# The first weight stream multiplies x times the norm weight; the token factor is put on when its sums leave PSUM

## The diff under test

"kvc" multiplies x times the norm weight (`x_split_hi`, `x_split_lo`, new `multiply_x`) and no longer waits for the token factor; VectorE multiplies the factor in as it takes the sums out of PSUM (`kvc_evac`, which ScalarE's copy did before). x is loaded and turned by feature halves: the first half of the features of all tokens, then weight chunk 0, then the second half; the second half is turned between the two halves of chunk 0. The fully normed operand, which "qa" and later streams need, is made from the residual beside "kvc" (`h1_scale` into new buffers `H1`, `h1_hi` and `h1_lo`) and takes the operand buffers' place as "kvc" has read them. The load of the parameter rows moves behind chunk 4, and turning them (`raw_x`), on TensorE and on VectorE, from the end of "kvc" to the end of "qa". Four semaphores of GpSimd become one counter (`pool_built`), which is left out of the diff below.

```diff
@@ -62,7 +62,7 @@
 SEED = 3
-FILL = 4
+FILL = 6
 
@@ -197,7 +200,9 @@
         xnat = ar(14336, 2, D)
-        hnat = ar(0, 2, D)
+        sq_out = ar(2048, 4, 1024)
+
+        H1 = [ar(at, 4, S1) for at in (0, 1024, 7168, 8192)]
         NGR = ar(18432, P)
@@ -513,8 +518,11 @@
 
-        def h1_psum(g):
-            return ps[:, 2 * g:2 * g + 2, :].rearrange("p b (a n) -> p (b a) n", a=2)
+        X_BANK = (4, 6, 2, 4)
+        X_PARTS = [(tt, half) for half in range(2) for tt in range(2)]
+
+        def x_psum(g):
+            return ps[:, X_BANK[g]:X_BANK[g] + 2, :].rearrange("p b (a n) -> p (b a) n", a=2)
 
@@ -572,11 +580,15 @@
             nc.sync.dma_start(NGR[0:DT], A["norm_g"].rearrange("a (t n) -> (a t) n", t=DT)).then_inc(S("norm_g_landed"), 16)
-            for part in range(4):
-                tt, cols = part // 2, slice(1024 * (part % 2), 1024 * (part % 2) + 1024)
-                nc.sync.dma_start(xnat[:, tt, cols], A["x"][0, P * tt:P * tt + P, cols]).then_inc(S(f"x_landed_{part}"), 16)
+            def load_x(half):
+                for tt in range(2):
+                    cols = slice(1024 * half, 1024 * half + 1024)
+                    nc.sync.dma_start(xnat[:, tt, cols], A["x"][0, P * tt:P * tt + P, cols]).then_inc(S(f"x_landed_{2 * half + tt}"), 16)
+
+            load_x(0)
+
             def load_params(i):
-                if i != 1:
+                if i != 0:
                     return
@@ -591,8 +603,9 @@
 
-            load_stream(sp_eng, "kvc", between=load_params)
-            for n in ("qa", "qb", "kvs"):
+            load_stream(sp_eng, "kvc", between=lambda i: load_x(1) if i == 0 else None)
+            load_stream(sp_eng, "qa", between=load_params)
+            for n in ("qb", "kvs"):
                 load_stream(sp_eng, n)
@@ -716,7 +729,8 @@
 
-            pool.wait_ge(S("xT_copied"), 7)
+            pool.wait_ge(S("xT_copied"), 4)
+            pool.wait_ge(S("x_diag"), 4)
             dci = dc_i.bitcast(mybir.dt.int32).rearrange("p (a n) -> p a n", a=2)
@@ -865,31 +879,51 @@
 
-            for part in range(4):
-                tt, cols = part // 2, slice(1024 * (part % 2), 1024 * (part % 2) + 1024)
+            def x_square(part):
+                tt, half = X_PARTS[part]
                 act.wait_ge(S(f"x_landed_{part}"), 16)
-                nc.scalar.activation(hnat[:, tt, cols], xnat[:, tt, cols], ACT.Square, scale=D ** -0.5,
-                                     accum_out=ms[:, part:part + 1]).then_inc(S("x_squared"), 1)
-                if part % 2 == 1:
-                    act.wait_ge(S("factor_ms"), tt + 1)
-                    nc.scalar.activation(ms[:, 6 + tt:7 + tt], ms[:, 4 + tt:5 + tt], ACT.Sqrt).then_inc(S("factor_rt"), 1)
+                nc.scalar.activation(sq_out[:, part, :], xnat[:, tt, 1024 * half:1024 * half + 1024], ACT.Square, scale=D ** -0.5,
+                                     accum_out=ms[:, 2 * half + tt:2 * half + tt + 1]).then_inc(S("x_squared"), 1)
+
+            def x_split_hi(g_):
+                act.wait_ge(S("xT_copied"), g_ + 1)
+                for t in range(4 * g_, 4 * g_ + 4):
+                    nc.scalar.activation(MH[:, t, 0:S1], RES[:, t, META:T2], ACT.Copy, scale=GC[:, t:t + 1]).then_inc(S("xh_ready"), 1)
+
+            x_square(0)
+            act.wait_ge(S("x_diag"), 1)
+            x_split_hi(0)
             split_hi(act, 0, 0)
+            x_split_hi(1)
+            split_hi(act, 0, 1)
+            for part in range(1, 4):
+                x_square(part)
+            x_split_hi(2)
+            act.wait_ge(S("factor_ms"), 1)
+            nc.scalar.activation(ms[:, 6:8], ms[:, 4:6], ACT.Sqrt).then_inc(S("factor_rt"), 2)
+            split_hi(act, 1, 0)
+            x_split_hi(3)
+            split_hi(act, 1, 1)
 
...
 
-            for g_ in range(4):
+            def h1_hi(g_):
                 act.wait_ge(src_ready, g_ + 1)
-                nc.scalar.activation(op(MH, S1)(g_), h1_psum(g_), ACT.Copy).then_inc(mh_ready, 1)
-                if g_ == 0:
-                    split_hi(act, 0, 1)
-                if g_ == 2:
-                    split_hi(act, 1, 0)
-            split_hi(act, 1, 1)
-
-            side("kvc", copy_to(qkvT[:, 8:12], ACT.Copy, S1))
+                act.wait_ge(half_done, 6 if g_ < 2 else 8)
+                nc.scalar.activation(op(MH, S1)(g_), H1[g_], ACT.Copy).then_inc(mh_ready, 1)
+
+            def h1_early(i):
+                if i == 3:
+                    h1_hi(0)
+                    h1_hi(1)
+
+            side("kvc", pre=h1_early)
+            h1_hi(2)
+            h1_hi(3)
+            act.wait_ge(acc_free, ST["qa"].p0)
             side("qa", copy_to(qkvT[:, 0:4], ACT.Copy, S1, scale=HD ** -0.5))
@@ -1381,55 +1415,61 @@
                 dve.sem_inc(S(n), SEED)
-            def raw_copy(g_, lo, n):
-                V.tensor_copy(RES[:, 4 * g_:4 * g_ + 4, META + lo:META + lo + n], h1_psum(g_)[:, :, lo:lo + n]).then_inc(S("xT_copied"), 1)
+            def raw_copy(g_):
+                dve.wait_ge(S("h1_psum"), g_ + 2)
+                V.tensor_copy(RES[:, 4 * g_:4 * g_ + 4, META:T2], x_psum(g_)).then_inc(S("xT_copied"), 1)
+
+            def x_split_lo(g_):
+                for t in range(4 * g_, 4 * g_ + 4):
+                    dve.wait_ge(S("xh_ready"), t + 1)
+                    V.scalar_tensor_tensor(out=ML[:, t, 0:S1], in0=RES[:, t, META:T2], scalar=GC[:, t:t + 1], in1=MH[:, t, 0:S1].bitcast(F),
+                                           op0=ALU.mult, op1=ALU.subtract).then_inc(S("xl_ready"), 1)
 
...
                 for t in range(4 * g_, 4 * g_ + 4):
-                    o = h1_psum(g_)[:, t % 4, :]
-                    ins = V.scalar_tensor_tensor(out=o, in0=o, scalar=GC[:, t:t + 1], in1=rstd[:, 0:S1], op0=ALU.mult, op1=ALU.mult)
+                    ins = V.scalar_tensor_tensor(out=H1[g_][:, t % 4, :], in0=RES[:, t, META:T2], scalar=GC[:, t:t + 1], in1=rstd[:, 0:S1],
+                                                 op0=ALU.mult, op1=ALU.mult)
                 ins.then_inc(src_ready, 1)
...
                 dve.wait_ge(mh_ready, g_ + 1)
-                V.tensor_tensor(op(ML, S1)(g_), h1_psum(g_), op(MH, S1)(g_).bitcast(F), ALU.subtract).then_inc(ml_ready, 1)
-
-            def x_factor(tt):
-                dve.wait_ge(S("x_squared"), 2 * tt + 2)
-                V.scalar_tensor_tensor(out=ms[:, 4 + tt:5 + tt], in0=ms[:, 2 * tt:2 * tt + 1], scalar=EPS1, in1=ms[:, 2 * tt + 1:2 * tt + 2],
-                                       op0=ALU.add, op1=ALU.add).then_inc(S("factor_ms"), 1)
-
-            def x_diag(tt):
-                dve.wait_ge(S("factor_rt"), tt + 1)
-                v.do(V.reciprocal(ms[:, 8 + tt:9 + tt], ms[:, 6 + tt:7 + tt]))
-                v.sync()
+                V.tensor_tensor(op(ML, S1)(g_), H1[g_], op(MH, S1)(g_).bitcast(F), ALU.subtract).then_inc(ml_ready, 1)
+
+            dve.wait_ge(S("h1_psum"), 1)
+            V.tensor_copy(GC, ps[:, 0, 0:DT]).then_inc(S("x_diag"), 1)
+            raw_copy(0)
+            raw_copy(1)
+            dve.wait_ge(S("x_diag"), 1)
+            dve.wait_ge(S("xT_copied"), 2)
+            x_split_lo(0)
+            x_split_lo(1)
+            raw_copy(2)
+            raw_copy(3)
+            dve.wait_ge(S("x_squared"), 4)
+            V.scalar_tensor_tensor(out=ms[:, 4:6], in0=ms[:, 0:2], scalar=EPS1, in1=ms[:, 2:4], op0=ALU.add, op1=ALU.add) \
+                .then_inc(S("factor_ms"), 2)
+            dve.wait_ge(S("xT_copied"), 4)
+            x_split_lo(2)
+            dve.wait_ge(S("factor_rt"), 2)
+            v.do(V.reciprocal(ms[:, 8:10], ms[:, 6:8]))
+            v.sync()
+            for tt in range(2):
                 V.tensor_scalar(DG[:, tt], ident[:, :], ms[:, 8 + tt:9 + tt], None, ALU.mult).then_inc(S("x_diag"), 1)
-
-            dve.wait_ge(S("h1_psum"), 1)
-            V.tensor_copy(GC, ps[:, 7, S1:S1 + DT]).then_inc(S("x_diag"), 1)
-            for tt in range(2):
-                for g_ in range(3):
-                    dve.wait_ge(S("h1_psum"), 4 * tt + g_ + 2)
-                    if tt and g_ == 2:
-                        x_factor(1)
-                    raw_copy(g_, P * tt, P)
-                if tt == 0:
-                    x_factor(0)
-                x_diag(tt)
-            dve.wait_ge(S("h1_psum"), 11)
-            V.tensor_copy(rstd[:, 0:S1], ps[:, 7, S1:2 * S1]).then_inc(S("x_diag"), 1)
+            x_split_lo(3)
+            dve.wait_ge(S("h1_psum"), 6)
+            V.tensor_copy(rstd[:, 0:S1], ps[:, 6, 0:S1]).then_inc(S("x_diag"), 1)
             dve.wait_ge(S("x_diag"), 4)
-            h1_scale(0)
-            h1_scale(1)
-            h1_lo(0)
-            h1_scale(2)
-            h1_lo(1)
-            dve.wait_ge(S("h1_psum"), 12)
-            raw_copy(3, 0, S1)
-            dve.wait_ge(S("xT_copied"), 7)
-            h1_scale(3)
-            h1_lo(2)
-            h1_lo(3)
+            for g_ in range(4):
+                h1_scale(g_)
+
+            def h1_los(i):
+                if i == 3:
```

(106 more changed lines are left out.)

## The computation

```python
def rms_norm(x, g): ...                  # x * rsqrt(mean(x*x) + 1e-6) * g
...
h = rms_norm(x, norm_g[l])
proj = h @ w_in[l]
q, kv, g_logits, z_a, uv, z_b, merge_logits = jnp.split(proj, SPLIT_IDX, axis=-1)
k_c, v_c, k_s, v_s, k_w, v_w = [...]     # from kv
```

## The kernel as it stood

| | |
|---|---|
| time, median of three | 2228.98 us (2228.43 to 2229.07) |
| profiled execution | 2230.15 us, span 2228.4 us |
| TensorE busy | 2199.2 us, 99% of the span |
| VectorE, ScalarE, GpSimd busy | 69%, 48%, 19% |
| chain that ended last | 91% TensorE |
| granted TensorE clock | mean 0.996; 0.50 from 20 to 26 us |
| TensorE's waits behind 46 us, largest | 1.8 us |

### Profiler output for the unedited kernel

How to read it: one execution, slowest core, us unless ns; L and a number is a source line. 1 busy time by engine, 2 the same in 40 slices (tenths; PEclk the granted TensorE clock), 3 DMA queues, 4 the chain that set the end, 5 groups by cost and what they waited for, 6 DMA issues and landing times.

```text
span 2228.4 us, 42797 instructions
## 1 busy us (share of the span) xinstructions
PE 2199.2 (99%) x18366; PEld 2159.9 (97%) x18366; DVE 1545.2 (69%) x2588; ACT 1080.6 (48%) x1593; POOL 417.1 (19%) x331
## 2 busy tenths in 40 slices
PE   7999999999999999999999999999999999999998
PEld 7999999999999999999999999999999999999998
DVE  5555666664565567669999988899846447777564
ACT  4345555554544455344333666554545444444443
POOL 5110000000000000088878300570001011100000
PEclk9999999999999999999999999999999999999999
DMA  7766545656556665555555566566555555555652
GB/s 225 191 116 188 152 152 178 187 164 194 176 188 188 189 189 171 162 164 164 184 167 180 175 173 179 162 190 189 177 180 171 157 161 171 167 160 154 208 188 95
DMA packets 378791, 385.86 MB, mean 173 GB/s; under 512 B 14086, under 2 KB 371862, under 8 KB 378408
## 3 DMA queue, kind: packets, MB, share of 16 engines
q1 hardware_dynamic: 374394, 378.54, 55.8%
q0 software_dynamic: 2464, 3.21, 1.5%
q10 hardware_dynamic: 1744, 1.38, 0.2%
HBM read 380.72 MB, written 4.12 MB: 173 GB/s over the span
## 4 chain that ended last, share of the span: by engine, by line
PE 91%; DVE 4%; DMA 2%; ACT 1%; issue 1%; SPq 1%; POOL 0%; ACTq 0%; DVEq 0%
PE ps L461 28%; PE ps L471 28%; PE ps L466 28%; DMA raw<-in_w_in_dram 2%; DVE wlo L412 1%; PE ps L2611 1%; PE ps L2660 1%; ACT whi L405 1%; PE ps L2456 1%; PE ps L2640 0%; PE ps L2427 0%; PE ps L2439 0%; PE ps L2680 0%; DVE op_lo L547 0%; DVE arena L1963 0%
## 5 line engine op out<-in xcount | busy, mean ns | idle before, releaser
L405 ACT ACTIVATE whi<-raw 128x1024 fp32r<-128x1024 f32 (+1 forms) x688 | 723.7, 1057 | 878.4 <-PE ps L471 840.7
L412 DVE TENSOR_TENSOR wlo<-raw,whi 128x1024 fp32r<-128x1024 f32 x554 | 672.8, 1223 | 472.9 <-ACT whi L405 472.0
L461 PE MATMUL ps<-op_hi,whi 128*128 128x256 f32 (+1 forms) x5440 | 786.6, 287 | 5.0 <-DVE op_lo L1395 4.2
L466 PE MATMUL ps<-op_lo,whi 128*128 128x256 f32 (+1 forms) x5440 | 773.0, 284 | 1.1 <-DVE op_lo L1714 0.6
L471 PE MATMUL ps<-op_hi,wlo 128*128 128x256 f32 (+1 forms) x5440 | 771.8, 284 | 0.3 <-POOL wlo L412 0.3
L461 PEld LDWEIGHTS ps<-op_hi,whi 128*128 128x128 f32 x5440 | 705.9, 188 | 14.6 <-issue 6.6
L466 PEld LDWEIGHTS ps<-op_lo,whi 128*128 128x128 f32 x5440 | 706.8, 188 | 1.9 <-DVE op_lo L547 1.0
L471 PEld LDWEIGHTS ps<-op_hi,wlo 128*128 128x128 f32 x5440 | 706.3, 188 | 0.6 <-POOL wlo L412 0.5
L412 POOL TENSOR_TENSOR wlo<-raw,whi 128x1024 fp32r<-128x1024 f32 x134 | 332.4, 2491 | 1051.3 <-ACT whi L405 1050.9
L1847 DVE SCALAR_TENSOR_TENSOR ps<-arena,param_cols,ps 128x257 f32<-128x257 f32 (+6 forms) x448 | 183.3, 490 | 0.4
L1529 DVE SCALAR_TENSOR_TENSOR arena<-arena,nslopes,ps 128x128 f32<-128x128 f32 (+1 forms) x64 | 23.5, 410 | 48.2 <-PE ps L2427 46.4
(11 more groups left out here) (386 smaller groups left out, 1404.2 us busy)
## 6 DMA issues: line engine op xcount, KB each, us to landing
raw<-in_e_w_in_dram SPq DMA_DIRECT2D x96, 1024.0 KB, 5.4
raw<-in_w_in_dram SPq DMA_DIRECT2D x84, 1024.0 KB, 5.3
raw<-in_o_w_in_dram SPq DMA_DIRECT2D x64, 1024.0 KB, 5.8
raw<-in_e_w_out_dram SPq DMA_DIRECT2D x32, 1024.0 KB, 5.3
raw<-in_w_out_dram SPq DMA_DIRECT2D x16, 1024.0 KB, 5.3
raw<-in_w_ple_gate_dram SPq DMA_DIRECT2D x16, 1024.0 KB, 5.3
raw<-in_o_w_out_dram SPq DMA_DIRECT2D x16, 1024.0 KB, 5.3
arena<-cum_rows SPq DMA_DIRECT2D x16, 544.0 KB, 6.4
```

What stands on the lines that cost most here:

```text
L405: nc.scalar.activation(half_view(whi[c % 2], c, n), half_view(raw[c % RING], c, n), ACT.Copy).then_inc(hi_ready, 1)
L412: own.tensor_tensor(half_view(wlo[c % 2], c, n), half_view(raw[c % RING], c, n), half_view(whi[c % 2], c, n).bitcast(F), ALU.subtract).the ...
L461: nc.tensor.matmul(o, hi8[c % 2][:, k, n * P:(n + 1) * P], MH[:, t, off:off + NT], start=(i % cpp == 0 and k == 0 and not (joint and n)), ...
L466: nc.tensor.matmul(o, hi8[c % 2][:, k, n * P:(n + 1) * P], ML[:, t, off:off + NT], start=False, stop=False, skip_group_check=joint)
```

## Timing with the edit

Change in run time: +0.86%.

The changed kernel takes 2247.76 us (median, 2246.61 to 2249.85) against 2228.74 us before, a ratio of 1.0086 with a 95% interval of 1.0069 to 1.0104. It is slower by 19.0 us, outside the range that was forecast. Its profiled execution has a span of 2245.8 us against 2228.4.

A forecast was written before the change was run, and what follows sets the result against it. TensorE was taken to bound the kernel, so the start of "qb" counted: 70.1 us against 70.3, 0.2 us sooner, with 1.3 us added for a half-clock spell. It predicted 2229.8 us, range 2225.3 to 2234.3.

The forecast's parts named there:

- 0.2 us sooner: Start of "qb": earlier end of "kvc" against the new wait for parameter copies, 70.1 us against 70.3.
- 1.3 us for the clock: Behind the wait ahead of "qb": a half-clock spell of about 2.7 us, at even odds, adds 1.3 us.
- GpSimd's 2.36 us for a half chunk: In "kvc": GpSimd's time for a half stays below TensorE's 2.82 us.
- ScalarE's squares: In "kvc": ScalarE's three squares hold chunk 1 back to about 22.5 us.
- the turns of x: In "kvc": half of x is turned by about 8.3 us, the second half inside the stream, 2.9 us.
- early spell at half clock: In "kvc": if a half-clock spell remains, the stream ends at 44 us instead of 41; 42 was taken.
- this rival: Both half-clock spells come: "qb" starts at 74.8 us, 4.5 later, 2233.5 us and a little over; chance of slower 0.16.

## Looking back

### Why the prediction was wrong

**The main cause of the measured outcome.** The change gave VectorE instructions with two inputs in SBUF and set them beside GpSimd, which was splitting weights, and each that fell beside one of GpSimd's instructions, of about 2.4 us, waited for it. Of the 16 that make x's low half, six did and took 2.3 to 2.6 us; the other ten took 0.48. In the changed kernel the four instructions that make the last part of x's low half took 9.79 us beside GpSimd; four of the same took 1.67 us when it was idle. With their x read from PSUM and nothing else altered, all 16 took 0.48 us each and the first stream ended at 43.4 us instead of 57.5; the kernel took 2239.27 us instead of 2247.76. With GpSimd's share of the first two weight chunks moved to VectorE instead, they also took 0.48 us, still from SBUF, and the stream ended at 42.6 us (2238.13 us in all). Before the change it ended at 46.72 us. The Trainium skill, page "SBUF — State Buffer", section "Who interferes with whom", states that a VectorE instruction with two SBUF inputs contends with a GpSimd instruction that reads SBUF. The trace agrees: 2.3 to 2.6 us each beside GpSimd, 0.48 us alone or with one input in PSUM.

**The sum of the loss.** The first stream ended 10.8 us later than before (57.5 against 46.7). From there to the start of "qb" it took 29.4 us instead of 23.6, 5.8 us more, of which 4.4 are the wait for the parameters' copies. The three groups behind took 5.5 us instead of 2.8, 2.7 more. That makes 19.3 us, against 19.2 by the chain at 95 us. A half-clock spell of 1.5 us near 173 us that only the profiled execution of the kernel before has takes the spans to 17.4 us apart; the median times are 19.0 apart.

**Step by step.** The forecast was 2229.8 us, no change beyond 0.2%. (Its own terms, 0.2 us sooner and 1.3 us for the clock, make 2230.1 us from 2228.98; the slip decides nothing.)

1. TensorE bounds the kernel, so what counts is when the third stream, "qb", starts. This held: the start of "qb" moved by 16.5 us, the clock behind it added 2.7, and behind it the 1.5 us near 173 us are the one large difference found.
2. The first stream ends at 41 to 44 us, 42 being taken. This is the step that failed, by 15.5 us: it ended at 57.5. The step compared GpSimd's 2.36 us for a half chunk with TensorE's 2.82 and had terms for ScalarE's squares and the turns of x. VectorE's making of x's low half, and what it costs beside GpSimd, stood at nothing, without a reason; it kept VectorE busy for 18.8 us where 6.7 are enough without the contention. With the contention taken away the stream ended at 43.4 and 42.6 us, inside 41 to 44, so the rest of the step was near, if a little early: the first products began at 13.0 us for 11.5, and those of the second chunk at 23.7 and 24.1 us for 22.5. The early spell at half clock did come, and was longer for the contention: the granted clock was 0.50 from 18 to 24 us, behind the start of a wait of 2.1 us for the low half, and again from 32 to 44 us, as TensorE waited for one tile at a time and shortly behind.
3. Turning the parameters at the end of the second stream, "qa", makes TensorE wait 4.5 us for VectorE's copies. Right in mechanism and size: 4.4 us.
4. With even odds a spell at half clock behind this wait costs 2.7 us. It came and cost 2.7 us. With the turning put back to the end of the first stream, wait and spell were gone and the kernel took 2240.41 us, 7.4 less. Counting it at half its price left 1.4 us out.
5. It ends slower, at 2233.5 us, if both spells at half clock come, the early one and that behind the wait. Both came, and the time was 14 us above it: this rival had the clock as the cause and not what made TensorE wait.

**A second place of the same kind, hidden by the first.** The 16 instructions that make the normed operand beside the first stream also read two SBUF tensors. With only the low half of x mended the first four of them fell beside GpSimd and the 16 took 13.8 us, the next stream's operand came late, TensorE waited 4.3 us and dropped to half clock, and of 14.1 us won only 8.5 were left. When they too read their factors from PSUM and the parameters were turned at the old place, the 16 took 6.4 us, both waits were gone and the kernel took 2226.31 us, 0.9986 of the kernel before (0.9977 to 0.9996). So the idea of the change is worth about 2.6 us once the contention and the late parameters are taken out.

**Where the trace of before had shown it.** In that kernel the low half of the operand was made from PSUM, and took 1.22 us beside GpSimd. VectorE's split of weights, with both inputs in SBUF, usually took 1.22 us as well, but its first two, with GpSimd still at work, took 2.38 and 3.41 (line, shortest, median and longest duration in ns):

```profile
L1395 DVE TENSOR_TENSOR op_lo<-ps,op_hi x4: 1216/1217/1225, 16.9 to 24.7; 128x1024 fp32r<-128x1024 f32 x4
```
```profile
L412 DVE TENSOR_TENSOR wlo<-raw,whi x17: 1215/1225/3414, 40.4 to 88.4; 128x1024 fp32r<-128x1024 f32 x17
```

The timelines of the two engines show how they met:

```profile
34.55 10.44 POOL L412 TENSOR_TENSOR wlo<-raw,whi 128x1024 fp32r<-128x1024 f32 x4 [6.44 <-ACT whi L405]
40.35 6.86 DVE L412 TENSOR_TENSOR wlo<-raw,whi 128x1024 fp32r<-128x1024 f32 x3 [14.40 <-ACT whi L405]
```

The longest of 17 equal instructions was the warning. The diff moves the low half of x from the first kind to the second.

**What stays open.** In the run with the low half of x from PSUM and the parameters put back, the median lies 4.2 us above the kernel before, but in its trace the compressed keys' matmuls start only 2.3 us later (78.25 against 75.96 us), and the two traced spans are 2.1 us apart. Most of the rest is which executions were traced: that of this run lies 0.7 us below its median of 2233.01, that of the kernel before 1.3 us above its median of 2228.83. What makes the executions of one kernel differ by 3 us and more is not shown.

### What to carry to other kernels

When an operand moves from PSUM to SBUF, count each VectorE instruction's SBUF tensor inputs and look at what GpSimd does at that time: with two inputs and GpSimd at work, price it at GpSimd's duration (here 2.4 us) and not at its own (0.48 us), once for each GpSimd instruction that it meets. A row of short instructions suffers most, since each one waits for a long one; reading one input from PSUM cost nothing here. A wait of TensorE of about 4 us can bring groups at half clock behind it, and they have to be priced too: 2.1 to 2.7 us here. And when work is moved to right ahead of a wait, look at its place in the queue of the engine that is waited for (here VectorE's), and not in TensorE's alone.

### What the runs showed of the hardware

- VectorE's short instructions and GpSimd's long ones took turns, one for one: four of VectorE's (1.67 us alone) took 9.79 us beside four of GpSimd's, of 2.38 us and, the other three together, 7.32 us. GpSimd waited as well, for about as long as one of VectorE's lasts: its instruction took 2.35 to 2.53 us beside these short ones, but 3.38 us once in the kernel before, beside VectorE's split of weights (1.22 us alone, 3.41 us there).
- The norm weight, one value for each partition, also came from SBUF in every one of these instructions. With one tensor input in PSUM it did not bring the wait: 0.48 us each.
- TensorE's granted clock was 0.50 behind each of the waits of 3.5 to 4.4 us ahead of "qa" and "qb". The eight matmuls that were usually 0.94 us apart were then up to 1.7 apart, for two to three groups. The Trainium skill, page "TensorE: Matmul & The Clock Gate", section "Part 1: The HAM clock gate", has the lower of the two levels as that of an idle engine; the 0.50 behind these waits agrees.
- Not every such wait cost the clock. Near 173 us, in the run with the low half of x from PSUM and the parameters put back, TensorE waited 3.65 us, kept a granted clock of 1.00, and its groups stayed 0.94 us apart. In the kernel before, a wait of 1.84 us at the same place of the work was followed by 0.50. What decides between the two is not shown.
